# A transformer layer on eight cores: the first local value chunk and its products move from behind the keys to between the local keys and the second queries

### Which function is being tuned?

```python
def dilated_attention(h, w_in, w_out):
    qkv = (h @ w_in).reshape(B_, S_, N_GROUPS, 3, HEADS_PER_GROUP, HEAD_DIM)
...
    q = rotary(qkv[:, :, :, 0], cos, sin) * (HEAD_DIM ** -0.5)
    k = rotary(qkv[:, :, :, 1], cos, sin)
    v = qkv[:, :, :, 2]
    outs, lses = [], []
    for g, (window, dilation) in enumerate(DILATION_PAIRS):
        o, lse = dilated_window_group(q[:, :, g], k[:, :, g], v[:, :, g], window, dilation)
...
    w = jax.nn.softmax(jnp.stack(lses, axis=0), axis=0)
    o = jnp.sum(w[..., None] * jnp.stack(outs, axis=0), axis=0)
    return o.reshape(B_, S_, ATTN_OUT_WIDTH).astype(h.dtype) @ w_out

def conv_ffn(h, w_up, conv_w, conv_b, w_down):
    gate, val = jnp.split(h @ w_up, 2, axis=-1)
    gp = jnp.pad(gate, ((0, 0), (CONV_WIDTH - 1, 0), (0, 0)))
    conv = conv_b
    for t in range(CONV_WIDTH):
        conv = conv + conv_w[t] * gp[:, t:t + S_]
    return (jax.nn.silu(conv) * val) @ w_down

# x is (1, 512, 1024); for the layer:
x = layer_norm(DEEPNORM_ALPHA * x + y, ln_g[i, 0], ln_b[i, 0])
f = conv_ffn(x, ffn_w_up[i], ffn_conv_w[i], ffn_conv_b[i], ffn_w_down[i])
x = layer_norm(DEEPNORM_ALPHA * x + f, ln_g[i, 1], ln_b[i, 1])
```

### Which lines change?

The chunk order of the front was key 0, key 1, query 0, key 2, query 1, key 3, query 2, query 3; it is now key 0, key 1, query 0, key 2, key 3, local value 0, query 1, query 2, query 3. The table transfer stands behind the third key chunk. TensorE multiplies local value 0 after local key 3 and before query 1. The result goes to another bank and is stored by ScalarE at once, into a tile of its own (`vloc_rows`) that no longer shares memory with a ring slot; so one wait of the DMA queue (for the second weighing) is gone. Engine orders are changed to match. The amount of work is the same.

```diff
 def chunk_order():
-    order = [("k", 0)]
-    for i in range(LOCALS):
-        order += [("k", i + 1)] if i + 1 < LOCALS else []
-        order += [("q", i)]
+    order = [("k", 0), ("k", 1), ("q", 0), ("k", 2), ("k", 3), ("local", 0)]
+    order += [("q", i) for i in range(1, LOCALS)]
...
-    order += [("local", p) for p in range(PAIRS)]
+    order += [("local", p) for p in range(1, PAIRS)]
...
-            free += [(t, "weighed" if t == local[-1] else "local") for t in (*turned[:2], *local)]
+            free += [(t, "local") for t in (*turned[:2], *local)]
...
+        LOCAL_BANKS = (K_BANK + 1, LOCAL_BANK + 1, LOCAL_BANK, LOCAL_BANK + 1)
...
-            for n in range(AT["k", 1] + 1, AT["k", 2]):
+            for n in range(AT["q", 0], AT["k", 3]):
                 load(n)
             sp.dma_start(coretab[:, 0:T_M1], core_tab[:, 0:T_M1]).then_inc(core_tab_in, 16)
             sp.dma_start(ident[:, :], ident_in).then_inc(ident_in_place, 16)
-            for n in range(AT["k", 2], AT["q", 2]):
+            for n in range(AT["k", 3], AT["q", 2]):
                 load(n)
...
+                if i == LOCALS and hh == 1:
+                    pe.wait_ge(local_stored, 1)
...
             queries(0)
             local_keys(2)
             turn_q(0)
-            queries(1)
-            scores(0)
             local_keys(3)
-            turn_q(1)
-            for i in range(2, LOCALS):
+            local_values(0)
+            for i in range(1, LOCALS):
                 queries(i)
                 scores(i - 1)
                 turn_q(i)
...
                 strided_keys(i, 1)
-            local_values(0)
             local_values(1)
             scores(STEPS - 1)
             local_values(2)
...
 # ScalarE
             copy_q(0)
             high(0)
+            high(1)
+            high_inputs(0)
+            high_inputs(1)
+            store_local(0)
+            high_inputs(2)
             copy_q(1)
-            high_inputs(0)
             exps(0)
-            high_inputs(1)
-            high_inputs(2)
             high_inputs(3)
             copy_q(2)
-            high_half(1, 0)
+            high_half(2, 0)
             copy_q(3)
-            high_half(1, 1)
+            high_half(2, 1)
...
 # VectorE
             rope_local(0)
             rope_local(1)
+            rope_q(0)
             low(0)
-            rope_q(0)
+            low(1)
             mask(0)
             rope_local(2)
             rope_q(1)
             mask(1)
             rope_q(2)
-            low(1)
+            low(2)
             rope_local(3)
...
 # GpSimd
             add_local(0)
             add_local(1)
-            add_local(2)
             for a in range(4):
                 low_inputs(a)
+            add_local(2)
             add_local(3)
```

More of the change, by code:

```diff
@@ L103, in low_parts @@
         what, c = ORDER[n]
-        by = "pool" if what == "q" and c > LOCALS or (what, c) == ("local", 0) else "dve"
+        by = "pool" if what == "q" and c > LOCALS or (what, c) == ("local", 1) else "dve"
         counts[by] += 2
@@ L277, in layer @@
             qrow = at("qrow", [ROWS, 2, CW])
-            with ExitStack() as raw:
-                vloc_rows = sb("vloc_rows", [P, D], F32, raw)
             keytab = at("keytab", [P, 2, S])
@@ L302, in layer @@
             y_odd = at("y_odd", [P, 2, H, J, RES])
+            vloc_rows = at("vloc_rows", [P, D])
             y = (y_even, y_odd)
@@ L462, in wait_free @@
                     sp.wait_ge(local_ready, PAIRS)
-                elif before == "weighed":
-                    sp.wait_ge(y_ready, 2)
                 elif before == "nat":
@@ L661, in local_values @@
                 if p == 0:
-                    pe.wait_ge(q_copied, STEPS)
+                    pe.wait_ge(k_terms, key_parts(0))
+                    pe.wait_ge(xw_low, 2)
                 if p == 1:
                     pe.wait_ge(q_terms, STEPS)
-                if p >= 2:
-                    pe.wait_ge(local_stored, p - 1)
+                if p == 2:
+                    pe.wait_ge(q_copied, STEPS)
+                if p == 3:
+                    pe.wait_ge(local_stored, 2)
                 high, low = (cols(t) for t in parts_of(n))
                 for first, count, c in ((ROWS, BACK, 0), (0, ROWS, CW)):
-                    o, ws = bank[0:count, LOCAL_BANK + p % 2, c:c + CW], slice(first, first + count)
+                    o, ws = bank[0:count, LOCAL_BANKS[p], c:c + CW], slice(first, first + count)
                     for k in range(KT):
@@ L961, in split_ahead @@
         def split_ahead(i):
-            return SPLIT_AT[AT["q", i + 1] if i + 1 < STEPS else AT["local", 0]]
+            return SPLIT_AT[AT["q", i + 1] if i + 1 < STEPS else AT["local", 1]]
         @block.scalar
@@ L1023, in store_local @@
                 cs = slice(p * CW, (p + 1) * CW)
[L1024 to L1028, removed]
+                act_(vloc_back[:, cs], bank[:, LOCAL_BANKS[p], 0:CW], ACT.Copy)
+                act_(vloc_rows[0:ROWS, cs], bank[0:ROWS, LOCAL_BANKS[p], CW:2 * CW], ACT.Copy).then_inc(local_stored, 1)
             for half in range(2):
@@ L1058, in _ @@
                     store_p12(MERGE_AT[i])
-            local0 = SPLIT_AT[AT["local", 0]]
+            local1 = SPLIT_AT[AT["local", 1]]
             def high_nat(half, part):
@@ L1066, in high_nat @@
                 act_(nat_high_half(half)[:, rs, :], nat_half(xnat, half)[:, rs, :], ACT.Copy).then_inc(nat_high, 1)
-            high(local0 + 2)
-            store_local(0)
-            high(local0 + 3)
+            high(local1 + 2)
             store_local(1)
@@ L1289, in low_nat @@
                    ALU.subtract).then_inc(nat_low, 1)
-            low(local0 + 2)
-            low(local0 + 3)
+            low(local1 + 2)
             mask(STEPS - 1)
```

### What does the profiler show before the change?

One profiled execution on the slowest core, in us unless ns is written; L12 is line 12 of the kernel. 1 busy time (PEld: TensorE's weight loads), 2 busy tenths in 40 slices (PEclk: granted clock), 3 DMA queues, 4 the chain that ended last, 5 costly groups with the idle time before them and its releaser, 6 DMA issues.

```text
span 331.3 us, 6460 instructions; the slowest of 8 cores (330.1 to 331.3 us)
## 1 busy us (share of the span) xinstructions
PE 316.0 (95%) x2725; PEld 261.1 (79%) x2725; DVE 198.1 (60%) x356; ACT 115.4 (35%) x224; POOL 84.0 (25%) x53
## 2 busy tenths in 40 slices
PE   3979999999999999999999999999999999999991
PEld 3959877878788878888889988888658977888650
DVE  0244564969876975998598652122456785556244
ACT  1102444254214614251533742122620853333110
POOL 0020625182936393476632000000010000000001
PEclk9999999999999999999999999999999999999998
DMA  6999999999973526071619899999999999999101
GB/s 169 295 314 327 339 327 331 314 343 332 341 263 113 186 69 253 2 252 23 234 42 299 298 300 324 331 325 343 336 352 311 336 335 342 332 316 342 51 0 32
DMA packets 13291, 84.30 MB, mean 254 GB/s; under 512 B 1616, under 2 KB 2384, under 8 KB 4048
## 3 DMA queue, kind: packets, MB, share of 16 engines
q1 hardware_dynamic: 13184, 83.78, 76.8%
q10 hardware_dynamic: 80, 0.13, 0.1%
HBM read 83.64 MB, written 0.26 MB: 253 GB/s over the span
## 4 chain that ended last, share of the span: by engine, by line
PE 65%; issue 24%; DMA 5%; DVE 2%; SPq 2%; ACT 0%; POOLq 0%; POOL 0%; DVEq 0%
PE bank L585 9%; PE bank L586 8%; PE bank L587 8%; DMA ring<-in_w 5%; PE bank L733 5%; PE bank L569 3%; PE bank L599 3%; PE bank L741 2%; PE bank L675 2%; PE bank L676 2%; PE bank L677 2%; PE bank L812 2%; PE bank L608 2%; PE bank L609 2%; PE bank L610 2%
## 5 line engine op out<-in xcount | busy, mean ns | idle before, releaser
L1155 DVE TENSOR_TENSOR ring_low<-ring,wh 128x1024 fp32r<-128x1024 f32 x34 | 55.7, 1672 | 26.8 <-ACT wh L977 26.5
L977 ACT ACTIVATE wh<-ring 128x1024 fp32r<-128x1024 f32 x50 | 50.4, 1048 | 13.7 <-DMA ring<-in_w 13.7
L585 PE MATMUL bank<-inputs,wh 128*128 128x512 f32 x128 | 51.6, 403 | 0.8 <-issue 0.5
L586 PE MATMUL bank<-inputs,wh 128*128 128x512 f32 x128 | 50.6, 395 | 0.0
L587 PE MATMUL bank<-inputs,ring_low 128*128 128x512 f32 x128 | 50.5, 394 | 0.0
L1454 POOL TENSOR_TENSOR ring_low<-ring,wh 128x1024 fp32r<-128x1024 f32 x16 | 45.4, 2859 | 11.7 <-ACT wh L977 11.7
L1468 POOL TENSOR_TENSOR krot<-krot 128x512 f32<-128x512 f32 x16 | 24.9, 1554 | 43.9 <-DVE krot L1185 43.9
L585 PEld LDWEIGHTS bank<-inputs,wh 128*128 128x128 f32 x128 | 24.0, 188 | 7.1 <-issue 1.4
L587 PEld LDWEIGHTS bank<-inputs,ring_low 128*128 128x128 f32 x128 | 24.1, 188 | 5.9
L1000 ACT ACTIVATE p<-p,stats 128x128 f32<-128x128 f32 (+1 forms) x24 | 9.9, 413 | 52.9 <-DVE stats L1218 52.9
L586 PEld LDWEIGHTS bank<-inputs,wh 128*128 128x128 f32 x128 | 24.1, 188 | 5.1
(11 more groups left out here) (185 smaller groups left out, 626.7 us busy)
## 6 DMA issues: line engine op xcount, KB each, us to landing
ring<-in_w SPq DMA_DIRECT2D x52, 1024.0 KB, 17.9
later<-in_w SPq DMA_DIRECT2D x18, 1024.0 KB, 17.9
xnat<-in_xnat SPq DMA_DIRECT2D x1, 2048.0 KB, 20.7
norms<-in_norms SPq DMA_DIRECT2D x1, 1793.0 KB, 13.0
xrest<-in_xt SPq DMA_DIRECT2D x2, 632.0 KB, 25.7
ring<-in_first SPq DMA_DIRECT2D x4, 256.0 KB, 6.0
ring<-in_w SPq DMA_DIRECT2D x2, 512.0 KB, 8.6
later<-in_w SPq DMA_DIRECT2D x2, 512.0 KB, 27.8
```

Of the source, the lines that this page charges most:

```text
L585: mm(o, high[:, k, cs], inputs[:, :, 0, k, :], start=k == 0, stop=False)
L586: mm(o, high[:, k, cs], inputs[:, :, 1, k, :], start=False, stop=False)
L977: act_(wh[m % SPLITS][:, hs], slot(n)[:, hs], ACT.Copy).then_inc(high_ready, 1)
L1155: tt(slot_low(n)[:, hs], slot(n)[:, hs], wh[m % SPLITS][:, hs].bitcast(F32), ALU.subtract).then_inc(low_dve, 1)
```

### What were the times without the change?

| what | value |
|---|---|
| time, median of 2 runs | 333.84 us (333.56 to 334.12) |
| profiled execution's own time | 333.74 us |
| its span, slowest core (all cores) | 331.3 us (330.1 to 331.3) |
| TensorE busy | 316.0 us, 95% |
| VectorE, ScalarE, GpSimd busy | 198.1, 115.4, 84.0 us |
| TensorE busy from 0 to 14, 14 to 32, 32 to 60 us | 8.30, 16.07, 27.55 us |
| TensorE busy from 60 to 190, 190 to 240, 240 to 331.3 us | 129.64, 50.00, 84.41 us |
| DMA rate from 14 to 32 and from 32 to 60 us | 320 and 329 GB/s |
| transfers: chunk, `coretab` first part, `ident` | 1024, 294, 64 KB |
| granted TensorE clock | 0.99 to 1.00 of full speed in every stretch |

### Faster or slower?

New time over old: 1.0066, so slower.

The changed kernel took 335.96 us (median of 11 runs, 335.04 to 336.99) against 333.82 us for the kernel before (10 runs, 333.11 to 335.14): ratio 1.0066, 95% interval 1.0050 to 1.0083, so 2.2 us slower (0.0066 times 333.8). In the profiled executions the spans of the eight cores lay between 330.1 and 331.3 us before, and between 331.3 and 333.5 us in the changed kernel. In some executions the cores of one die, or of both, ran at a lower granted clock and took longer; all ratios, here and in the experiments, leave those out.

The account below looks back on a forecast made before the run. TensorE was taken to bound the kernel wherever the change acts, so only waits could change the time. Minus 1.1, plus 0.7 and minus 0.5 us made it 0.9 us faster: 332.9 us, range 331.9 to 334.6.

Parts of the forecast that it names:

- 5.8 us suffice: At the keys' end, one local value product fewer covers the last rotation and scores; the remaining 5.8 us product is enough.
- 0.7 us for the scores of local step 1: Behind scores 0, the chain to scores 1 takes 5.0 us, TensorE covers 4.3, so it waits 0.7 us.
- The gains of 1.1 and 0.5 us: Front: third key chunk no longer queues behind the tables, minus 1.1 us; small waits ahead of strided keys go, minus 0.5.
- the later tables: Front: tables land near 23.4 instead of 20.27 us; first two rotations still end by 27, before the 28.2 us need.
- the split of the value chunk: Ahead of the moved local value product: the chunk lands near 30.4 us and is split by 34.
- The slot that comes free earlier: The freed slot lets transfers start earlier, where nobody waits for them; no gain was counted.
- The strongest other way, 335.0 us,: Late ScalarE input splits delay GpSimd's key 2 addition, VectorE falls behind, before strided keys: 2 us new waits, 335.0 us.

### Why was the prediction wrong?

The forecast was 332.9 us, 0.9 us faster, with 334.6 us as the top of the range; the kernel took 335.96 us, 2.2 us slower.

**The main cause.** Moving one local value product forward opened two waits of TensorE, 1.4 us ahead of the scores of local step 1 and 1.5 us ahead of the scores of the last step. With both removed by two small edits (VectorE rotates query 1 ahead of key 2, and makes the last key addition itself in GpSimd's place) and the product left at its new place, the ratio to the kernel before fell from 1.0066 to 0.9970; with the first edit alone it was 1.0009, with the second alone 1.0022.

**The step that failed: "5.8 us suffice" at the keys' end.** The forecast held that one product of 5.8 us, where there had been two, would still cover the last rotation and scores, and put no wait there. TensorE waits 1.46 us. The last key product ends near 176.4 us, but VectorE then rotates the other half of the keys, copies probabilities and only then rotates the last half, until 181.2, and GpSimd adds until 183.6, while TensorE is free at 182.2. In the kernel before this addition was done 4.2 us ahead of its use (177.5 against 181.7 us): that reserve had to be compared with the 5.8 us product taken away, and the forecast has no number for it. The difference of 1.6 us is close to the measured wait of 1.46. With the addition made by VectorE this wait was gone on all cores and the ratio was 1.0022.

**The term that was mis-sized: 0.7 us for the scores of local step 1.** The wait came out at 1.39 us. The mechanism was the right one: mask, rotation of key 2 and rotation of query 1 run in a row on VectorE behind the scores of step 0, while TensorE has one turn and one query product to do. That work of TensorE, with the scores of step 0, lasted 4.4 us (4.3 said). The chain took 5.8 us where 5.0 were said, because the last operation of the query's rotation took 1.13 us instead of 0.41: GpSimd was at work beside it, and with the two kept apart by order it took 0.40 and the wait was 0.7, the forecast's size. The slow form stood in the trace of before, too, at query 1: 1.00 us against 0.40 for query 0. These are the two in VectorE's timeline of the kernel before:

```profile
31.36 0.40 DVE L1205 TENSOR_TENSOR qpad<-qt 128x136 f32<-128x136 f32 x1
...
39.59 1.00 DVE L1205 TENSOR_TENSOR qpad<-qt 128x136 f32<-128x136 f32 x1
```

**The gains of 1.1 and 0.5 us were read off the one core that had both waits.** The forecast gave 1.1 us for moving the table transfer behind the third key chunk. No core of the changed kernel waits for the third key chunk, and with the tables put back six of eight do, by 0.2 to 2.1 us. So the wait went as said. But it had been read off core 6, which had the longest of all (1.9 us); three cores had none and the mean of the eight was 0.6. The four cores of that kernel whose second key product began by 13.2 us waited 0.7 to 1.9 us for the chunk; the four that began it at 14.0 us or later waited 0.2 us or not at all. The forecast also took off 0.5 us for small waits ahead of the strided keys. That core had 0.45 us there (the forecast leaves it out where it calls the 1.93 us the one wait before 60 us), and the other seven had no idle time from 32 to 60 us. All these waits are gone in the changed kernel, but by the median of the cores the first strided product started 6.8 us later, of which the moved product is 5.8: 1.0 us lost, where the new wait is 1.4. So about 0.4 us came back there, not the 1.6 us of both gains in the sum. How much the table move by itself gives to the kernel's time the runs could not resolve: with the tables put back the ratio was 1.0087 (1.0055 to 1.0119), against 1.0066.

**What held.** In the changed kernel no wait of TensorE is put down to the later tables or to the split of the value chunk; the granted clock of the slowest core was 1.00 in every stretch from 14 to 240 us, before and after. The slot that comes free earlier brought nothing measurable: TensorE was busy throughout from 190 to 240 us in both kernels.

**The strongest other way, 335.0 us,** had the direction and in part the place. It blamed ScalarE's late input splits, which would hold up GpSimd's addition for key 2, and a late VectorE. That addition ended at 49.7 us, well ahead of its use at 53.2. VectorE was late ahead of the scores of step 1, and a late input split on GpSimd was what it ran beside there; the loss at the keys' end this way did not have.

### What carries over to other kernels?

When work is moved off a place where an engine is always busy, it also leaves as cover: list every chain on other engines that ran beneath it, read how long before its use each result was ready, and compare that reserve with the piece taken away. Where the reserve is smaller, the order of two helpers on the feeding engine, or one small operation given to another engine, may repair it: here 2.85 us of waits were removed by two edits of a few lines. And read a wait on all cores before its removal is booked as a gain; the slowest core of one execution may be an exception.

### What did the runs show of the hardware?

VectorE and GpSimd stretch each other's operations, and the profile shows the stretch as busy time, not as idle. These rows are from VectorE's timeline of the changed kernel and, behind it, GpSimd's:

```profile
47.36 0.30 DVE L1195 TENSOR_TENSOR qt<-bank,coretab 64x136 f32<-64x136 f32 x1
47.69 1.13 DVE L1199 TENSOR_TENSOR qpad<-qt 128x136 f32<-128x136 f32 x1
```

```profile
46.90 0.44 POOL L1453 TENSOR_TENSOR inputs<-xrest,inputs 128x120 fp32r<-128x120 f32 x1 [3.25 <-ACT inputs L990]
47.29 1.27 POOL L1454 TENSOR_TENSOR inputs<-xrest,inputs 128x512 fp32r<-128x512 f32 x1
```

GpSimd is at work from 46.90 us on. The VectorE operation at 47.36 reads one operand from PSUM (`bank`) and takes its usual 0.30 us; the one at 47.69 reads both from SBUF, takes 1.13 instead of 0.41, and ends at 48.82, just behind GpSimd's end at 48.56. GpSimd's own operation kept its usual 1.27 us. At the other place GpSimd's addition began at 181.29, 0.05 us behind a VectorE subtraction with two SBUF inputs, and took 2.30 us instead of 1.29, about as much more as one of the two subtractions takes alone (1.2 us); the second subtraction took 2.29 us. The Trainium skill, page "SBUF — State Buffer", section "SBUF: two separate sides", says of the ports that the two engines share: "The shared pair is an exclusive lock, not a bandwidth split", taken for a whole instruction by a VectorE operation with two SBUF inputs or by a GpSimd operation that reads SBUF, whichever starts first. By that rule, the trace agrees at both places: the engine that started second lost about what was left of the other's operation (0.72 us of 0.87 at the first place, 1.01 of 1.2 at the second), and the operation with a PSUM operand kept its pace. With the two kept apart by order alone the operations ran at 0.40 and 1.27 us.
